# One inference step of a hybrid decoder layer on eight cores: DRAM inputs and state outputs stored in the shape of their SBUF tiles, and one visit to the memory key weights

## The edit

1. Each weight is given as one flat float32 array, tile after tile; a tile's 128 partitions lie one after another, each 8 KB in one piece (6 KB for the last part of `w_down`). Before, a partition's piece was eight runs of 1 KB.
2. Sample states come in and go out as `[128, heads * columns]`, so a partition is 4 KB in one piece; before it was 4 runs of 1 KB (retention) or 8 of 512 B (gated delta). The prompt's states go out likewise, and the prompt's convolution state goes out as `[128, 72]` in one DMA instead of three that gather single float32 elements.
3. All float32 constants and parameter columns are one array `cf`, loaded by one DMA on SyncE's queue instead of 17; the bf16 ones are one array `cb`, one DMA instead of 7 on GpSimd's queue.
4. The memory keys are needed in two orientations. Before, four `w_xk` tiles were visited twice, the second time reloaded from scratch after `w_xv`. Now both products are made in the first visit, so the plan has four loads (and four scratch stores) fewer, and the order of matmuls and copies in the memory stage differs.

The host side of the layouts (numpy) is outside the measured time.

```diff
-    plan = full("w_xk") + full("w_xv") + full("w_xk") + proj + [("ph", n, 0, 0, 0) for n in range(1)] + branch
+    plan = full("w_xk") + full("w_xv") + proj + [("ph", n, 0, 0, 0) for n in range(1)] + branch
...
+def weight_tiles():
+    at, size = {}, {}
+    for key in weight_plan()[0]:
+        if key[0] != "ph" and key not in at:
+            at[key] = size.get(key[0], 0)
+            size[key[0]] = at[key] + 128 * key[2] * key[4]
+    return at, size
...
+        def w_src(key):
+            W, _, nk, _, ncols = key
+            return WD[W][W_AT[key]:W_AT[key] + 128 * nk * ncols].rearrange("(p c) -> p c", c=nk * ncols)
...
         def pool_precast(E, key):
-            src = WD[W][r0:r0 + nk * 128, c0:c0 + ncols].rearrange("(k p) c -> p k c", p=128)
-            E.e.dma_start(out=scratch[key].rearrange("p (k c) -> p k c", c=ncols), in_=src).then_inc(*K.to(f"w_pre{n // 4}", n, 16))
+            E.e.dma_start(out=scratch[key], in_=w_src(key)).then_inc(*K.to(f"w_pre{n // 4}", n, 16))
...
         def pool_wload(E):
-                src = WD[W][r0:r0 + nk * 128, c0:c0 + ncols].rearrange("(k p) c -> p k c", p=128)
-                E.e.dma_start(out=wslot[s][:, 0:nk * ncols].rearrange("p (k c) -> p k c", c=ncols), in_=src).then_inc(*K.to(*arrives(i), 16))
+                E.e.dma_start(out=wslot[s][:, 0:key[2] * key[4]], in_=w_src(key)).then_inc(*K.to(*arrives(i), 16))
...
-            E.e.dma_start(out=SRin[p].rearrange("d (h v) -> d h v", v=RDV), in_=sret[b].rearrange("h d v -> d h v")).then_inc(*K.to(f"s_ret_in{p}", b, 16))
+            E.e.dma_start(out=SRin[p], in_=sret[b]).then_inc(*K.to(f"s_ret_in{p}", b, 16))
...   (the same for sgdn, srs, sgs, srp and sgp)
         def sp_consts(E):
-            for t, src in ((ident_f, "c_ident"), (ones_f, "c_ones"), (tri_f, "c_tri"), (mincl, "c_mincl"), (rkd, "c_rkd")):
-                q.dma_start(out=t[:], in_=cst[src]).then_inc(*K.to("const_sp", src, 16))
-            with nc.allow_non_contiguous_dma(reason="small param column loads"):
-                for t, src, n in ((gmix_c, g_mix, 8), (gx_c, g_x, 8), (gmem_c, g_mem, 8), (gffn_c, g_ffn, 8), (ggn_c, g_gn, 8), (ggdn_c, g_gdn, 1)):
-                    q.dma_start(out=t[:], in_=src.rearrange("(k p) -> p k", p=128), allow_slow_non_contiguous=True).then_inc(*K.to("const_sp", t.name, 16))
-                for i in range(4):
-                    q.dma_start(out=cw[:, i * 24:(i + 1) * 24], in_=convw[i].rearrange("(c p) -> p c", p=128),
-                                allow_slow_non_contiguous=True).then_inc(*K.to("const_sp", ("cw", i), 16))
...
+            E.e.dma_start(out=CF[:], in_=cf).then_inc(*K.to("const_sp", "all", 16))
         def pool_consts(E):
-            for t, src in ((ident_b, "c_ident"), (ones_b, "c_ones"), (perm_b, "c_perm"), (m16, "c_m16"), (moff, "c_moff"), (rdt, "c_rdt")):
-                E.e.dma_start(out=t[:], in_=cst[src]).then_inc(*K.to("const_pool", src, 16))
-            E.e.dma_start(out=rqd[:], in_=cst["c_rqd"]).then_inc(*K.to("const_pool", "all", 16))
+            E.e.dma_start(out=CB[:], in_=cb).then_inc(*K.to("const_pool", "all", 16))
...
         def pe_mem(E):
-            for h in range(NQ):
-                wi, t = pe_w(E)
-                for j in range(CPT):
-                    pe_fm(E, ("memT", h, j), t, 8, WC, j, MEMT, NMEM, ("mem_k", (h, j)), wi if j == CPT - 1 else None)
+                if W == "w_xk" and tau == 1:
+                    for j in range(CPT):
+                        pe_fm(E, ("memT", h, j), t, 8, WC, j, MEMT, NMEM, ("mem_k", (h, j)), wi if j == CPT - 1 else None)
...
         def sp_states(E):
-            for i in range(3):
-                E.e.dma_start(out=scp[i].rearrange("(c p) -> p c", p=128), in_=HALO[:, :].rearrange("p (c i) -> p c i", i=3)[:, :, i],
-                              allow_slow_non_contiguous=True).then_inc(*K.to("state_out", ("conv", i), 16))
+            E.e.dma_start(out=scp, in_=HALO[:, :]).then_inc(*K.to("state_out", "conv", 16))
```

## The program it belongs to

```python
def mem_kv(mem, mem_norm_g, w_xk, w_xv):            # 256 memory rows, D = 1024
    mn = rmsnorm(mem, mem_norm_g)
    return (mn @ w_xk).reshape(b, m, X_HEADS, X_HD), (mn @ w_xv).reshape(b, m, X_HEADS, X_HD)

def layer(x, s_ret, s_gdn, conv_buf, mk, mv, pos0, ...):
    y, s_ret, s_gdn, conv_buf = mixer_block(rmsnorm(x, norm_mix_g), s_ret, s_gdn, conv_buf, pos0, ...)
    x = x + y                                       # retention and gated delta rule, then w_out
    x = x + cross_attn(rmsnorm(x, norm_x_g), mk, mv, w_xq, w_xo)
    x = x + swiglu(rmsnorm(x, norm_ffn_g), w_gate, w_up, w_down)
    return x, s_ret, s_gdn, conv_buf

# prompt: 2048 rows from zero states; sample: 1 row for each sequence, from states
# retention (4 heads, 128 x 256) and gated delta (8 heads, 128 x 128) in float32
xp, sr_p, sg_p, sc_p = layer(xp, zeros, zeros, zeros, mk_p, mv_p, 0, *lw)
xs, sr_s, sg_s, sc_s = layer(xs, state_ret, state_gdn, state_conv, cache_mem_k, cache_mem_v, PAST_LEN, *lw)
```

## The kernel as it stood

| what | value |
|---|---|
| time, median of 3 runs (lowest, highest) | 3212.11 us (3205.33, 3216.82) |
| span of the profiled execution, slowest core | 3209.4 us |
| spans of the eight cores | 3187.3 to 3209.4 us |
| mean granted TensorE clock, cores 0 to 3 / 4 to 7 | 0.839 / 0.836 |
| TensorE matmuls busy | 2152.3 us (67%) |
| VectorE busy | 1733.3 us (54%) |
| ScalarE busy | 1413.5 us (44%) |
| DMA packets, MB | 313070, 546.15 |
| packets under 512 B, under 2 KB (cumulative) | 47872, 201040 |
| chain that ended last: PE, DVE, DMA, issue, ACT, SyncE's queue | 38%, 21%, 13%, 11%, 11%, 5% |

### Profiler output for the unedited kernel

How to read it: one execution, slowest core, us unless ns; L and a number is a source line. 1 busy time by engine, 2 the same in 40 slices (tenths; PEclk the granted TensorE clock), 3 DMA queues, 4 the chain that set the end, 5 groups by cost and what they waited for, 6 DMA issues and landing times.

```text
span 3209.4 us, 57839 instructions; the slowest of 8 cores (3187.3 to 3209.4 us)
## 1 busy us (share of the span) xinstructions
PE 2152.3 (67%) x19093; PEld 1746.4 (54%) x19093; DVE 1733.3 (54%) x3545; ACT 1413.5 (44%) x3207; POOL 191.8 (6%) x287
## 2 busy tenths in 40 slices
PE   1665454576755877776786678666866696769684
PEld 1444353455544656655575557555755585557573
DVE  1244343566525655666666656665666656665531
ACT  0242554435513355445534653464436443744220
POOL 2111001000011000000000000000010000100000
PEclk9787665678887989898988889888988897889797
DMA  8999799855297543666266626662667265725459
GB/s 124 196 208 177 117 176 198 140 171 171 84 195 179 192 152 106 207 220 208 93 214 218 210 80 205 218 218 79 214 196 239 73 221 184 256 73 190 148 172 85
DMA packets 313070, 546.15 MB, mean 170 GB/s; under 512 B 47872, under 2 KB 201040, under 8 KB 312768
## 3 DMA queue, kind: packets, MB, share of 16 engines
q1 hardware_dynamic: 188720, 416.26, 42.7%
q0 software_dynamic: 124064, 126.19, 21.3%
HBM read 532.87 MB, written 77.93 MB: 190 GB/s over the span
## 4 chain that ended last, share of the span: by engine, by line
PE 38%; DVE 21%; DMA 13%; issue 11%; ACT 11%; SPq 5%; DVEq 1%; ACTq 0%; POOL 0%; POOLq 0%
PE PS L404 20%; PE PS L413 5%; PE PS L2021 3%; DMA wslot<-w_in 3%; DVE tmpA_p L1294 3%; DMA wslot<-scr 2%; DMA scr<-wslot 2%; DMA wslot<-w_up 1%; DVE hnT_p L388 1%; SPq L765 1%; DMA XF_p<-sgdn 1%; DMA wslot<-w_down 1%; ACT xn_p L364 1%; PE PS L809 1%; PE PS L1555 1%
## 5 line engine op out<-in xcount | busy, mean ns | idle before, releaser
L404 PE MATMUL PS<-hnT_p,wslot 128*128 128x256 bf16 x7424 | 961.2, 290 | 122.5 <-DVE hnT_p L388 48.6
L404 PEld LDWEIGHTS PS<-hnT_p,wslot 128*128 128x128 bf16 x7424 | 750.8, 104 | 270.7 <-issue 142.4
L1294 DVE SCALAR_TENSOR_TENSOR tmpA_p<-CIN_p,cw,tmpA_p 128x256 f32<-128x256 f32 x576 | 279.0, 484 | 61.7 <-DVE tmpA_p L1294 1.4
L2021 PE MATMUL PS<-wslot,FA_p 128*128 128x256 bf16 x1408 | 171.3, 280 | 56.6 <-DMA wslot<-scr 26.7
L2021 PEld LDWEIGHTS PS<-wslot,FA_p 128*128 128x128 bf16 x1408 | 139.6, 101 | 80.0 <-issue 60.7
L2130 DVE TENSOR_TENSOR FA_p<-tmpA_p,PS 128x256 bf16<-128x256 f32 x176 | 73.0, 418 | 194.3 <-PE PS L404 129.6
L1555 PE MATMUL PS<-WA_p,WB_p 128*128 128x128 bf16 (+1 forms) x512 | 103.9, 261 | 76.8 <-ACT WA_p L1660 34.5
L396 PE MATMUL PS<-ident_b,xn_p 128*128 128x128 bf16 x400 | 40.4, 281 | 150.2 <-DVE xn_p L379 150.1
L413 PE MATMUL PS<-wslot,FA_p 128*128 128x256 bf16 x1024 | 130.8, 281 | 12.5 <-DVE FA_p L1905 11.2
L2106 DVE TENSOR_TENSOR XF_p<-XF_p,PS 128x256 f32<-128x256 f32 x128 | 53.5, 418 | 157.0 <-PE PS L2021 131.0
L1291 DVE TENSOR_SCALAR tmpA_p<-CIN_p,cw 128x256 f32<-128x256 f32 x192 | 67.0, 349 | 127.5 <-ACT CIN_p L1241 124.2
(11 more groups left out here) (448 smaller groups left out, 4648.1 us busy)
## 6 DMA issues: line engine op xcount, KB each, us to landing
wslot<-scr SPq DMA_DIRECT2D x638, 512.0 KB, 4.6
scr<-wslot SPq DMA_DIRECT2D x58, 512.0 KB, 7.8
wslot<-w_in POOLq DMA_DIRECT2D x36, 512.0 KB, 21.5
XF_p<-cmk POOLq DMA_DIRECT2D x16, 1024.0 KB, 6.5
wslot<-scr SPq DMA_DIRECT2D x28, 384.0 KB, 6.2
ORX_p<-xp POOLq DMA_DIRECT2D x8, 1024.0 KB, 6.7
XF_p<-xp POOLq DMA_DIRECT2D x8, 1024.0 KB, 7.0
yp<-XF_p POOLq DMA_DIRECT2D x8, 1024.0 KB, 8.9
```

The lines of the kernel that those rows point to most:

```text
L404: ins = E.e.matmul(pb(b, ntok), lhsT=wv(t, k, ncols, j * 128, 128), rhs=src[:, k * ntok:(k + 1) * ntok], start=(k == 0), stop=(k == nk - 1))
L1294: E.e.scalar_tensor_tensor(out=CACC[r][:], in0=CIN[cc % 8][:, i:i + TB], scalar=cw[:, i * 24 + cc:i * 24 + cc + 1], in1=CACC[r][:], op0=AL ...
L2021: ins = E.e.matmul(pb(b, WC)[0:P.tw, :], lhsT=P.FA[:, kk * P.tb + tau * P.tw: kk * P.tb + (tau + 1) * P.tw], rhs=wv(tiles[g][1], k, WC, 0, ...
```

## Expected

Outside the steady blocks, transfers in small pieces, not bytes, were taken to bound the kernel. Stage savings of about 188 us, less some 10 for overlap, gave 3035 us, range 2980 to 3110.

## Timing with the edit

The edit saved 3.4% of the run time.

The changed kernel takes 3106.55 us in the median of four runs against 3214.47 us, and 0.9656 of the time before (95% interval 0.9629 to 0.9683), that is about 110 us less. The other three are 3098.3, 3101.5 and 3111.6 us, and the experiments are compared with 3101.5.

What follows compares the result with a forecast made beforehand.

Steps and rivals of the forecast that it cites:

- Start: Loading of constants at the start: landing near 17 us with two large transfers instead of 55.2, saving 38 us.
- End: Last scratch load, beside single-element convolution stores: 27.1 us where such loads usually take 4.6; saving 20 us.
- Key weights' second visit: Reloading of the key weights: dropping it was claimed to be worth little, with no figure.
- Projections: Block 0, about 170 us at 198 to 213 GB/s: some 133 at 262, and a shorter cast; saving 35 us.
- first use of the feed-forward weights: Stage of 145 us at 178 GB/s: 47 us saved by bytes, 35 taken, as TensorE is busy for 87.
- Sample states: Stage of about 235 us: 162 at 262 GB/s, but block 0's arithmetic begins to bound; saving 60 of 73 us.
- Steady blocks: From about 1000 us on: scratch is read exactly as before, so their time stays.
- The way to the other side: Stages limited by eight cores' float32 reads keep their length; clock drops later, 1% of 2200 us: near 3230; slower: 0.02.

## Afterwards

### Why the direction was right and the middle of the sum was not

The forecast was 3035 us (2980 to 3110), 177 us less than before; measured were about 110 less. **The main cause of what was gained lies at the two ends:** the kernel before with only its constants in two arrays and its convolution state in one DMA takes 0.981 of its time, 60 of the 110 us (45 to 76). The other 50 come from the single visit to the key weights and the states' layout together: with those two added to that kernel, and all weights still read by rows (pieces of 1 KB), it takes 0.9623. The weights' own layout adds nothing to that: 0.9656 with it. Put back one at a time in the changed kernel, the separate constants cost 47 us and the single-element stores 54, which is more than the 60 that both gave. The stores hit some cores and not others, and in the run with them put back the slowest core is 40 us above the median core, in the kernel before 12. That this makes up the whole difference is not shown.

The stages below are: the start, up to the first store of a sample state; the sample states; the first use of the feed-forward weights; steady blocks; the end.

- **Start, forecast 38 us: right.** The first normalisation moved from 60.5 to 17.6 us, and putting back the 24 separate loads made the start 38.5 us longer and the kernel 47. What the time went into was SyncE's issuing: the column loads of the convolution weights alone hold its queue for 20 to 27 us (cores 4 and 3), one of them for 13.5 and 16.5.
- **End, forecast 20 us for a weight load slowed by the single-element stores: the mechanism was right, the term too small.** With the single-element stores put back, the kernel takes 54 us more, and the median core 27. I had read one weight load of 27.1 us on one core, and missed two things. The stores of one core slow the weight loads of another: in the run with them put back, the slowest core waits 29.7 us for a load, and that is over 24 us before it issues such a store itself. And they slow the last stores: in the kernel before, the store of the prompt's retention state landed after 12.4 to 43.8 us and that of the sample rows after 10.5 to 37.1, in the changed kernel after 8.0 to 8.9 and 3.0 to 3.2. The Trainium skill ("DMA: Bandwidth & Descriptors", Specifications) puts the smallest transfer for full rate at 512 B; the trace agrees as far as it goes: 12 KB in pieces of 4 B landed after 40.5 us, 512 KB in large pieces after 4.5.
- **Key weights' second visit, forecast "little": wrong.** The single visit is worth about 12 us: with all weights by rows in both kernels, the next normalisation starts at 64.9 us with it and at 76.7 without. In the kernel with two visits TensorE has half the work for each tile, runs out of tiles and waits for `w_xv` until 43.9 us.
- **Projections 35 us, first use of the feed-forward weights 35 us: this is the step that failed.** It took 262 GB/s, seen where bf16 weights are reloaded, as the rate that the casts would reach. The profile counts what lands, and a cast from float32 to bf16 reads twice that. The casting queue (q0) and SyncE's (q1), with packets, MB and share of 16 engines, in the kernel before (core 4, 120 to 210 us), in the changed kernel with all weights by rows and in the changed kernel (both core 3, 88 to 160 us):

```profile
q0 software_dynamic: 18586, 9.03, 88.3%
q1 hardware_dynamic: 2431, 8.35, 26.3%
...
q0 software_dynamic: 15127, 7.29, 89.2%
q1 hardware_dynamic: 1957, 6.67, 25.6%
...
q0 software_dynamic: 2466, 8.37, 77.0%
q1 hardware_dynamic: 1959, 6.68, 24.8%
```

With casts counted twice these are (2 x 9.03 + 8.35) / 90 us = 293 GB/s, (2 x 7.29 + 6.67) / 72 us = 295 and (2 x 8.37 + 6.68) / 72 us = 325. So the layout raised the rate by a tenth. For 262 GB/s landed with the mix of the kernel before it would have had to be about 398, an estimate: 262 x (2 x 9.03 + 8.35) / (9.03 + 8.35). Part of what the casts gained, the stores to scratch between them lost: a cast and a store land after 21.5 and 7.8 us before, and after 15.2 and 11.2 in the changed kernel (medians). The layout was worth 11.5 us in the start, and the first use of the feed-forward weights fell from 143 to 133 us (from the normalisation ahead of it to the first product that waits long for `w_down`). With the weights in bf16, half the bytes, the start fell by 48 us at once. The Trainium skill (same page, Specifications) gives about 358 GB/s of DRAM bandwidth per core; the trace agrees in so far as the stages stood at 293 to 325, but no run here separates DRAM from the DMA engines.

- **Sample states, forecast 60 us, measured 4: the forecast gain exists and was taken away by the other half of the change.** With the states in one piece and the casts beside them by rows, the stage takes 196 to 198 us instead of 251 to 257. The casts beside them are 32 weight tiles that go from DRAM to scratch, two for each sample sequence. With those in large pieces too it takes 246: the casts now land in 10 to 15 us (medians by matrix, core 3) where they took 18 to 78 with the weights by rows, at the moment at which the next state is awaited, and the load of a gated-delta state takes 23 us instead of 13. A forecast by total bytes cannot see this, as the bytes are the same; what changed is who gets them first. The trade is not quite even: the slow casts hold the next block's rows back by 33 us, but the kernel with only these 32 casts by rows takes 3090.3 us, 11 less than with them in large pieces. That the layout of these casts does it is shown; by what mechanism it holds the state loads stays open. I first blamed the size of the 16 KB packets; with scratch rows padded so that the packets hold 4 KB, the stage stayed at 247 us, so that part fell. The Trainium skill (same page, "Queues, rings and completion order") has each DMA engine take turns between queues packet by packet. By that rule larger pieces win a queue a larger share; 13 against 23 us agrees, the run with 4 KB packets does not, if what the profile calls a packet is meant.
- **Steady blocks, forecast unchanged: right** (2147.9 and 2142.3 us). The way to the other side, a lower clock later, did not come: the mean granted clock went from 0.838 to 0.843.

That the measured time lies within the stated range, by 3 us, is in part luck, as most terms of the sum did not come true: the start gave more than its 38 us, as the single visit and the weights' layout shortened it too, while projections, sample states and first use, forecast at 130 us together, gave some 11.5, 4 and 2 to 10.

Open remains how the 50 us divide: the single visit and the states' layout were not each run alone on the kernel before, and the states' part depends on the casts beside them. The run with the states by heads was made on a chip that is 20 us slower for the kernel before, which leaves its difference from the changed kernel between 0 and 25 us. Its sample stage of 266 us against 246 points to the upper end: it was profiled at a lower granted clock, but in another run on that chip this stage took 197 us on the cores at 0.82 and 198 on those at 0.84.

### What to carry to other kernels

Where a DMA-bound stage is priced, count a cast by the bytes that it reads, and take the rate of like traffic; if that rate is nearly reached already, larger pieces mostly shift who waits. A transfer that is off the critical path and becomes faster competes harder at the moment at which it is issued: look at what is awaited just then, and at what stands behind it in its queue. Gathers and scatters of single elements cost most where everything waits for them, at the start and the end, and there a few kilobytes were worth more than the layout of all weights. When such a store costs time, look at the loads of the other cores as well, not only at those behind it in its own queue.

### What the runs showed of the hardware

- Stores of single elements on one core slow the loads of another: with them, a weight load of 512 KB takes up to 29.7 us on a core that has issued none yet, and without them at most 7.2 us on any core in the last stage.
- The issue itself costs the queue's engine. Three stores of 12 KB in 4 B pieces took SyncE 0.7, 10.9 and 25.2 us to issue (kernel before, core 4). SyncE's DMAs that load `sret`, 512 KB each, in 512 pieces before (ns min/median/max, core 4):

```profile
L765 SPq DMA_DIRECT2D FA_p<-sret x11: 472/3937/7963, 213.4 to 575.9; - x11
```

and in 128 pieces after (core 3):

```profile
L783 SPq DMA_DIRECT2D FA_p<-sret x11: 340/607/1668, 158.0 to 515.9; - x11
```

- A cast from DRAM to DRAM did not gain by its pieces. From 300 to 490 us on core 3 the casting queue takes 37.3% of 16 engines for 17253 packets before, 66 ns each, and with 1024 packets of 512 B a tile that is 67 us of one engine's time; after, 48.3% for 11.54 MB, of which a tile is 0.524, is 67 too.
- A cast from DRAM to SBUF gains more: 88.3% of 16 engines in 90 us for 9.03 MB is 141 us for a megabyte landed before, and 65.3% in 85 us for 8.37 MB is 106 after. The rate of the stage rose only from 293 or 295 to 325 GB/s.
